# Three reorderings in the paired input projections of a hybrid block: a Pool operation, a group of ScalarE casts, a VectorE operation

### What does this kernel compute?

```python
def hybrid_layer(x, w_in, conv_w, conv_b, ...):
    proj = jnp.einsum("bld,de->ble", x, w_in)
    q, k, v, z_attn, z_ssm, xbc, dt_raw = jnp.split(proj, IN_SPLITS, axis=-1)
    attn = sliding_window_attention(q, k, v, sinks) * jax.nn.silu(z_attn)
    xbc = jax.nn.silu(causal_depthwise_conv(xbc, conv_w, conv_b))   # 4 taps
    ...
```

### What does the change do?

GpSimd makes the low part of the next couple's A12 after the fourth sum and the three sums of the next couple, and no longer ahead of them. ScalarE casts the fourth group of input sums before the third cover tile is evacuated and the loop over couples begins, and no longer inside the first couple between snap V and snap 5. VectorE makes the low part of the next couple's A11 before the second tap group of the previous couple, and no longer behind it.

```diff
@@ gpsimd
             for n in range(last + 1):
                 low(n, "S1")
                 low(n, "S3")
-                if n < last:
-                    low(n + 1, "A12")
                 fourth_sum(n)
                 if n < last:
                     three_sums(n + 1)
+                    low(n + 1, "A12")
                     low(n + 1, "S2")
@@ scalar
             cast(0, "S1")
             cast(0, "S3")
+            turned_high("4", lambda k: 5 * HK + 2 * k + 2)
             cover(2)
@@
                 snap(n, "V")
-                if n == 0:
-                    turned_high("4", lambda k: 5 * HK + 2 * k + 2)
                 snap(n, "5")
@@ vector
                 low(n, "A22")
+                if n < last:
+                    low(n + 1, "A11")
                 if n:
                     taps(n - 1, 0)
-                if n < last:
-                    low(n + 1, "A11")
                 join(n, "11")
```

### What does the profiler show before the change?

The page is one execution under the profiler, slowest core; times in us unless marked ns, Lnnn a source line. Parts: engine busy times, 40 slices in busy tenths (PEclk is TensorE's granted clock), DMA queues, the critical chain, the costliest instruction groups (busy, mean ns, idle before and its releaser), DMA issues. The chain is left out here.

```text
span 3043.8 us, 50560 instructions
## 1 busy us (share of the span) xinstructions
PE 2874.5 (94%) x20590; PEld 2266.7 (74%) x20590; DVE 1981.1 (65%) x2956; ACT 1322.0 (43%) x2433; POOL 931.0 (31%) x612
## 2 busy tenths in 40 slices
PE   6999788889999999998999999999989999999998
PEld 4888278777788887886787767777768877776776
DVE  3999855556655557878363566688573626656885
ACT  3010433353544444454353444675334524447643
POOL 3443012213655550003553211042145522111421
PEclk8999799999999999999999999999999999999999
DMA  5211600031222226223334221685423351217754
GB/s 217 57 49 28 235 4 4 18 139 56 84 83 83 84 77 252 82 102 104 97 111 138 92 70 49 226 272 178 153 86 111 111 159 57 63 63 254 244 163 149
DMA packets 296711, 350.34 MB, mean 115 GB/s; under 512 B 12672, under 2 KB 236288, under 8 KB 292256
## 3 DMA queue, kind: packets, MB, share of 16 engines
q1 hardware_dynamic: 226656, 276.71, 27.8%
q10 hardware_dynamic: 69824, 70.39, 7.0%
HBM read 272.48 MB, written 74.58 MB: 114 GB/s over the span
## 5 line engine op out<-in xcount | busy, mean ns | idle before, releaser
L3373 PE MATMUL PS<-x_high_sb,w_high_sb 128*128 128x512 f32 x544 | 234.3, 431 | 0.6 <-PEq L2773 0.6
L3828 PE MATMUL PS<-w_high_sb,attn_high_sb 128*128 128x512 f32 x512 | 217.2, 424 | 13.1 <-DVE attn_low_sb L4121 8.6
L3373 PE MATMUL PS<-x_high_sb,w_low_sb 128*128 128x512 f32 x544 | 214.7, 395 | 0.0
L3373 PE MATMUL PS<-x_low_sb,w_high_sb 128*128 128x512 f32 x544 | 213.6, 393 | 0.0
L2031 PE MATMUL PS<-h_high_sb,up_parts_sb 128*128 128x512 f32 x640 | 204.1, 390 | 2.7 <-DVE up_parts_sb L2107 1.8
L3828 PE MATMUL PS<-w_low_sb,attn_high_sb 128*128 128x512 f32 x512 | 200.9, 392 | 0.0
L3828 PE MATMUL PS<-w_high_sb,attn_low_sb 128*128 128x512 f32 x512 | 200.9, 392 | 0.0
L526 DVE SCALAR_TENSOR_TENSOR mix_sb<-rkq_sb,cols_sb,mix_sb 128x1024 f32<-128x1024 f32 x120 | 197.7, 1648 | 3.9
L3036 PE MATMUL PS<-x_sums_sb,couple_parts_sb 128*128 128x512 f32 x780 | 191.4, 391 | 0.0
L3477 POOL CAST w_high_sb<-xbc_sb 128x1024 fp32r<-128x1024 f32 x32 | 37.8, 1182 | 436.1 <-PE PS L3373 361.2
L3036 PEld LDWEIGHTS PS<-x_sums_sb,couple_parts_sb 128*128 128x128 f32 x780 | 147.3, 189 | 30.5
(11 more groups left out here) (604 smaller groups left out, 7394.2 us busy)
## 6 DMA issues: line engine op xcount, KB each, us to landing
couple_raw_sb<-w_in SPq DMA_DIRECT2D x44, 512.0 KB, 5.2
ada_slots_sb<-ada_w SPq DMA_DIRECT2D x16, 1024.0 KB, 6.4
xbc_sb<-w_in SPq DMA_DIRECT2D x32, 512.0 KB, 3.8
decays_sb<-running_sums SPq DMA_DIRECT2D x16, 1024.0 KB, 7.8
attn_raw_sb<-state_out ACTq DMA_DIRECT2D x32, 512.0 KB, 3.5
attn_raw_sb<-attn ACTq DMA_DIRECT2D x28, 512.0 KB, 6.8
wo_raw_sb<-w_up SPq DMA_DIRECT2D x24, 512.0 KB, 4.7
xbc<-couple_staged_sb ACTq DMA_DIRECT2D x24, 512.0 KB, 3.2
```

The lines of the kernel that those rows point to most:

```text
L3373: last = pe.matmul(PS[:, 2 * pair(n) + half, :], a[:, n % 2, k], b[:, k, half * NH:(half + 1) * NH], start=k == 0 and a is WH and b is HH, ...
L3828: last = pe.matmul(PS[:, bank(u), :], a[:, u % 2, q], b[:, i % WS], start=q == 0 and a is AH and b is WH, stop=q == KT - 1 and a is AL)
```

### How long did it take before?

| | |
|---|---|
| median of three runs | 3046.1 us (3045.58 to 3047.8) |
| the profiled execution | 3045.58 us, span 3043.8 us |
| busy: PE / PEld / DVE / ACT / POOL | 94% / 74% / 65% / 43% / 31% |
| block products of the couples (L3036) | from 1432.2 us in the first layer; they end after 2463.5 us in the second |
| longest idle time of PE at L3036 | 5.0 us and 5.2 us, once in each layer, ended by DVE L3194 ("join 22") |
| granted clock in the first of these | 0.72 mean over 1448.70 to 1453.70 us |
| cover activation L3059, snap L3082 on ACT | 1.03 us, 0.59 us |

### What was expected?

TensorE was taken to set the pace in the paired projections. From 3046.1 us, +33 for ten waits, +9 for slow clock and about 0 for the first couple gave 3088 us, range 3076 to 3100, chance 0.95 slower.

### Did it help?

Change in run time: +1.8%.

| | before | after |
|---|---|---|
| median | 3045.84 us (4 runs) | 3101.1 us (4 runs, 3097.67 to 3105.2) |
| ratio | | 1.0182, 95% interval 1.0164 to 1.0200 |
| span of the profiled execution | 3043.8 us | 3106.8 us |
| A11 of the first couple to the plain tile behind the couples, first layer | 1432.21 to 1628.64: 196.4 us | 1434.16 to 1658.79: 224.6 us |
| the same, second layer | 2254.31 to 2451.11: 196.8 us | 2290.08 to 2515.51: 225.4 us |

The change made the kernel 55 us slower. The couples of the two layers take 28.2 + 28.6 = 56.8 us more. The other 6 us of the profiled execution lie in stages whose instructions are the same; that execution was longer than any of the four timed ones.

The account below looks back on a forecast made before the run.

Parts of the forecast that it names:

- Main cause: Paired projections: taps behind A11's low part wait for ScalarE's cast; TensorE idles some 3.3 us, ten times, +33 us.
- how many waits lower the clock: Behind the ten TensorE waits: half lower the clock, about 1.8 us each, 9 us added; none gives 0, all 18.
- the first couple as a wash: First couple: the 5.00 us wait goes, S2 waits 4.7 us for A11's snapshot instead; about 0.
- the late low part of A12: GpSimd's later low part of A12 in the couples: ends some 2 us before its use, costs nothing.
- The strongest way to the other side: Couples: taps still end before S3, first couple's wait vanishes with its slow clock, 2 x 7 us, giving 3032; faster 0.03.

### Why the prediction had the direction right and the size too small

**Main cause, as predicted.** The prediction was that VectorE's second tap group (the adds that free a PSUM bank), put behind the low part of the next couple's block product A11, would wait for a ScalarE cast that stands behind a snapshot, and so free the bank for TensorE's next product, A12, too late: ten waits of some 3.3 us. The trace after has ten waits of TensorE ended by the taps, 3.18 us each, and the ten couples hold 49.1 of the 56.9 us by which the couples grew. With that reordering alone the kernel took 3100.29 us against 3049.73 for the kernel before, 1.66% more (interval 1.51 to 1.81). With the same order but the cast moved ahead of the evacuation it took 3048.48 us against 3050.84 (ratio 0.9982 to 1.0010), and no such wait was left. The taps waiting for the cast are the cause.

**First step that failed: how many waits lower the clock.** The prediction took half of the ten, at 1.8 us each, 9 us. All ten did: over the 3.6 us behind each wait the clock was 0.52 to 0.60 on average, and the ten couples together grew by 49.1 us, where 33 + 9 = 42 had been forecast. The ten waits are 31.8 us of it. Another 0.3 us each come with a wait even where the clock holds (a couple with a wait of 1.86 us and no slow clock was 2.1 us longer), so the clock cost some 14 us. The two waits of the kernel before that had shown the fall were 5.0 and 5.2 us long; that shorter ones would do it less often was a guess, and it was wrong at 3.2 us. Behind those two waits the clock was 0.50 for 3.6 us, and after the change it was 1.00 again for the 9.0 us behind a slow stretch. These levels are the 1.2 and 2.4 GHz that the Trainium skill gives (TensorE: Matmul & The Clock Gate, What's actually happening).

**Second step that failed: the first couple as a wash.** The prediction held that in the first couple of each layer a wait of 5.0 us at the block product A22 would go and one of 4.7 us at S2 would come, for a sum of about 0. The first half is right: the wait at A22 is gone. The second was computed with VectorE's input sums ending when they ended before, and it looked at GpSimd's new order only for the late low part of A12, which indeed cost nothing (ready 2.3 us before A12 could start). But that order also brings GpSimd's weight sums forward, beside VectorE's input sums. Of these eight sums five then took 1.6 to 1.8 us, where one did before; the others took 0.69. ScalarE's casts and the snapshot behind them came late, and S2 waited 8.5 us in each layer: 7.8 us together. The runs tell the two apart. With ScalarE's order alone one of the eight sums was stretched, S2 waited 4.54 us and the time was that of before (ratio 0.9969 to 1.0006). With GpSimd's order added four were stretched, S2 waited 7.5 us and the kernel was 0.13 to 0.45% slower. So each further stretched sum adds about the 1.0 us by which it is longer to that wait: three make 4.5 into 7.5, and four, with the whole change, make it 8.5.

That VectorE and GpSimd stretch each other could be seen before the change, in the same couple of the kernel before, where the weight sums met VectorE's low parts in place of its input sums (the low parts take 0.68 us after the change):

```profile
1442.80 1.62 DVE L3177 TENSOR_TENSOR x_sums_sb<-x_plain_sb,x_sums_4a_sb 128x512 fp32r<-128x512 f32 x1 [3.15 <-ACT x_sums_4a_sb L3087]
...
1444.03 1.54 POOL L2925 TENSOR_TENSOR couple_sums_sb<-couple_raw_sb 128x512 f32<-128x512 f32 x1 [0.17 <-POOL couple_sums_sb L2925]
...
1444.34 1.78 DVE L3177 TENSOR_TENSOR x_sums_sb<-x_plain_sb,x_sums_4b_sb 128x512 fp32r<-128x512 f32 x1
```

The Trainium skill (SBUF — State Buffer, SBUF: two separate sides) tells of a port pair that a VectorE operation with two SBUF inputs and a GpSimd operation that reads SBUF take as an exclusive lock. The stretched operations here have two SBUF inputs and agree with it (1.6 to 1.8 us in place of 0.69), though no run shows the port itself.

**The sum.** 49.1 us in the ten couples and 7.8 in the first ones make 56.9; the median rose by 55.3, to 3101.1 us, 1.1 above the end of the range of 3076 to 3100. That excess is smaller than the spread of the runs (3097.67 to 3105.2); the two mis-sized terms, 49.1 in place of 42 and 7.8 in place of 0, are read from the trace and do not hang on it. The strongest way to the other side needed taps that still end in time and a first couple that loses its wait. With VectorE's new order only the run that moved the cast ahead had the first, and no run had the second: where the wait at A22 went, one at S2 came.

### What carries over to other kernels?

An in-order engine that gets an operation put ahead of another takes over that operation's waits: look at when its inputs are ready, not only at how long it runs (0.69 us here, with 4.45 us of waiting in front). Price a new TensorE wait with the slow clock behind it, here 3.2 us of waiting for 4.9 us of time. And when VectorE or GpSimd work is moved, look at what the other will be doing at that moment, since an operation's duration in the old trace need not hold in the new one.

### What did the runs show of the hardware that was not expected?

The granted clock fell behind every one of ten waits of 3.18 us, and, when the second tap group left out one of its three taps, behind four of ten waits of 1.86 us, at about 1.5 us a time. Over the waits themselves it was still 0.92 to 1.00; most of the slow time lay in the matmuls that followed. VectorE operations of 0.69 us took 1.6 to 1.8 us beside GpSimd's sums, and those took up to 1.8 us there and 1.3 us alone.
